# The conv stage of a hybrid decoder layer: the first 1024 tokens in half-width sweeps, and seven tiles of x ahead of the small constants

**Profiler page.** One profiled execution on the slowest core, in us unless ns is written; L12 is line 12 of the kernel. 1 busy time (PEld: TensorE's weight loads), 2 busy tenths in 40 slices (PEclk: granted clock), 3 DMA queues, 4 the chain that ended last, 5 costly groups with the idle time before them and its releaser, 6 DMA issues.

```text
span 1225.4 us, 18756 instructions; the slowest of 8 cores (1205.9 to 1225.4 us)
## 1 busy us (share of the span) xinstructions
PE 963.3 (79%) x6696; PEld 497.2 (41%) x6696; DVE 566.8 (46%) x968; ACT 593.4 (48%) x920; POOL 149.7 (12%) x177
## 2 busy tenths in 40 slices
PE   2798987787978677785583599699998678885897
PEld 1344444345533334342242244355554334343443
DVE  2789956444542343343644566354333513132242
ACT  3577766995546457366565343254652122222211
POOL 4000010001020000000000013210012023222210
PEclk9999988999998789786687599899999879798899
DMA  9921171109412010041001012765376877777842
GB/s 177 190 57 54 35 80 19 18 7 140 62 15 38 1 18 1 1 52 18 1 1 18 1 36 53 95 89 85 53 121 129 165 187 172 173 172 157 186 131 78
DMA packets 99671, 94.52 MB, mean 77 GB/s; under 512 B 6002, under 2 KB 80018, under 8 KB 99580
## 3 DMA queue, kind: packets, MB, share of 16 engines
q0 software_dynamic: 52928, 43.10, 26.6%
q1 hardware_dynamic: 46652, 50.22, 14.0%
HBM read 116.16 MB, written 20.24 MB: 111 GB/s over the span
## 4 chain that ended last, share of the span: by engine, by line
PE 52%; DMA 15%; DVE 11%; ACT 9%; issue 9%; SPq 1%; POOL 1%; DVEq 0%; ACTq 0%; POOLq 0%
PE pp L657 22%; PE pp L1025 8%; PE pp L923 5%; DMA o_ssm_s<-ar 5%; DVE mix L1223 3%; DMA hn<-w_out 3%; DMA ar<-st_ssm 3%; PE pp L850 2%; ACT ar L1881 2%; DMA y_p<-ar 2%; PE pp L784 2%; DMA mix<-x_p 2%; DVE ar L1408 2%; PE pp L780 1%; DVE mix L1422 1%
## 5 line engine op out<-in xcount | busy, mean ns | idle before, releaser
L657 PE MATMUL pp<-hn,ring 128*128 128x512 bf16 (+1 forms) x1760 | 369.0, 361 | 25.0 <-ACT ar L1881 12.3
L657 PEld LDWEIGHTS pp<-hn,ring 128*128 128x128 bf16 x1760 | 153.6, 100 | 196.4 <-issue 50.6
L1223 DVE SCALAR_TENSOR_TENSOR mix<-pp,ar,mix 128x509 f32<-128x509 f32 (+1 forms) x144 | 97.5, 740 | 20.1 <-ACT mix L1699 19.7
L1556 DVE TENSOR_TENSOR ar<-pp,ar 128x512 f32<-128x512 f32 (+1 forms) x34 | 23.2, 690 | 161.2 <-PE pp L1025 158.5
L1025 PE MATMUL pp<-hn,mix 128*128 128x512 bf16 (+1 forms) x420 | 96.7, 382 | 0.0
L508 POOL TENSOR_TENSOR ar<-ar 128x1 f32<-128x1 f32 (+1 forms) x53 | 39.7, 749 | 379.9 <-DVE ar L1563 144.8
L1025 PE MATMUL pp<-ring,mix 128*128 128x512 bf16 (+1 forms) x300 | 83.0, 432 | 0.0
L2008 ACT CAST ar<-ar 128x512 bf16<-128x512 f32 x32 | 19.6, 618 | 118.7 <-DMA ar<-st_ssm 118.7
L501 POOL DMA_DIRECT2D ring<-w_in x27 | 24.0, 894 | 319.8 <-PE pp L657 288.1
L1025 PEld LDWEIGHTS pp<-hn,mix 128*128 128x128 bf16 (+1 forms) x420 | 41.9, 100 | 51.0 <-issue 3.2
L842 PE MATMUL pp<-ar 128*128 128x128 bf16 x128 | 13.8, 273 | 59.5 <-DVE ar L1408 59.5
(11 more groups left out here) (301 smaller groups left out, 1715.6 us busy)
## 6 DMA issues: line engine op xcount, KB each, us to landing
ring<-w_in POOLq DMA_DIRECT2D x27, 512.0 KB, 10.4
mix<-x_p SPq DMA_DIRECT2D x16, 512.0 KB, 7.0
ar<-ck POOLq DMA_DIRECT2D x16, 512.0 KB, 6.0
ar<-x_p SPq DMA_DIRECT2D x16, 512.0 KB, 5.7
ar<-cv POOLq DMA_DIRECT2D x16, 512.0 KB, 8.6
ar<-st_ssm SPq DMA_DIRECT2D x32, 256.0 KB, 4.4
y_p<-ar SPq DMA_DIRECT2D x16, 512.0 KB, 4.4
o_ssm_s<-ar SPq DMA_DIRECT2D x32, 256.0 KB, 6.1
```

The lines of the kernel that those rows point to most:

```text
L657: ins = e.matmul(bank(b)[:, 0:n], w[:, k, (c % 2) * 128:(c % 2) * 128 + 128], hnT[:, k, lo:lo + n], start=k == 0, stop=k == 7)
L1223: e.scalar_tensor_tensor(to, row[:, 0:509 + kk] if q == 0 else row[:, kk:kk + 509], cwc[:, c, 1 + kk:2 + kk], to, ALU.mult, ALU.add).then_ ...
```

**Old kernel.**

- time, median of 3 runs: 1224.55 us (1219.4 to 1229.55)
- the profiled execution's own time: 1226.92 us
- span of its slowest core (core 3): 1225.4 us; the cores 1205.9 to 1225.4
- PE, ACT, DVE busy over the span: 79%, 48%, 46%
- first and last tap on VectorE (L1223): 39.41 us and 164.0 us
- taps of the stage (L1223): 144, 97.5 us busy
- one norm of a tile on VectorE (L1216): 1.28 us
- one copy of a turned tile on ScalarE (L1689): 1.01 us
- DVE busy in 60 to 80 us, 80 to 100, 100 to 120, 120 to 150: 14.8, 19.9, 19.0, 28.8 us
- mean DMA share in 0 to 60 us, 60 to 80 us: 0.91 to 1.13, 0.11

**Task.**

```python
hn = rmsnorm(x, norm_g)
proj = jnp.einsum('btd,de->bte', hn, w_in)
gm_uv, gm_gate, ssm_z, ssm_xbc, ssm_dt, mem_q, mem_gate = jnp.split(proj, SPLIT_POINTS, axis=-1)
...
xp = jnp.concatenate([conv_state, xbc], axis=1)
y = lax.conv_general_dilated(xp, conv_w[:, None, :], window_strides=(1,), padding='VALID',
    dimension_numbers=('NWC', 'WIO', 'NWC'), feature_group_count=CONV_DIM)   # CONV_DIM = 1536
xbc = jax.nn.silu(y + conv_b)
...
dt = jax.nn.softplus(dt_raw + dt_bias)
y, h_new = ssd_scan(xs, dt, a, bm, cm, ssm_state)      # chunks of 128 tokens
y = y * jax.nn.silu(z)
```

**Patch.** The order of the units becomes a list, `UNITS`. For the first two pieces the channel blocks come in halves: six blocks of piece 0, the same six of piece 1, then the other six of piece 0 and of piece 1. Pieces 2 and 3 run as before. Tiles 4 to 7 are squared and normalized at units 0 to 4 and turned behind unit 5; the tables `MEAN_AT` and `TURN_AT` place the others at units 12 and on. The z projections and dt matmuls of pieces 0 and 1 stand together behind unit 23 (four z projections, eight dt groups). In the load queue, tiles 3 to 6 of x stand ahead of the 14 constants, and tile 7 behind them. GpSimd issues weight block xbc 3 and its own constants after the factor of tile 3 and no longer after that of tile 1.

```diff
--- before.py
+++ after.py
@@ -298,6 +298,15 @@
 
         return (0, 512) if q == 0 else (509 * q + 3, 509) if q < 4 else (2039, 9)
 
+
+    UNITS = [(c, q) for half in range(2) for q in range(2) for c in range(6 * half, 6 * half + 6)] + [(c, q) for q in (2, 3) for c in range(12)]
+
+    MEAN_AT = {t: t - 4 if t < 8 else 12 * (t // 4 - 1) + 2 * (t % 4) for t in range(4, 19)}
+    TURN_AT = {t: 5 if t < 8 else MEAN_AT[t] + 5 for t in range(4, 19)}
+
+    def tiles_at(table, u):
+        return [t for t in sorted(table) if table[t] == u]
+
     def width(i):
         return 64 if i == 16 else 128
 
@@ -378,7 +387,8 @@
         rows(2)
         for dst, src in ((ident_f[:, :], c_ident), (cwrow[0:1, :], conv_b), (cwrow[1:5, :], conv_w)):
             e.dma_start(out=dst, in_=src).then_inc(*H.mark("filter"))
-        rows(3)
+        for t in range(3, 7):
+            rows(t)
         for dst, src in ((hv[:, 0:16], dt_bias.partition_broadcast(128)), (hv[:, 16:32], a_log.partition_broadcast(128)),
                          (hv[:, 32:48], d_skip.partition_broadcast(128)), (strow[0:48, :], st_conv),
                          (colrow[0:8, :], ssm_norm_g.rearrange("o (c p) -> (o c) p", c=8)), (colrow[8:16, :], gm_norm_g.rearrange("o (c p) -> (o c) p", c=8)),
@@ -386,7 +396,7 @@
                          (utri, c_utri), (utri_s[0:64, 0:64], c_utri_s), (utri_s[0:64, 64:128], c_utri_s), (same_s[0:64, 0:64], c_same_s), (same_s[0:64, 64:128], c_same_s),
                          (seqm_t[0:64, :], c_seqm_t), (gains_m, mem_norm_g.partition_broadcast(128))):
             e.dma_start(out=dst, in_=src).then_inc(*H.mark("consts"))
-        for t in range(4, 19):
+        for t in range(7, 19):
             rows(t)
 
         sp.wait_ge(*D.at("tail", "cp", 2))
@@ -513,11 +523,11 @@
             root("norm", t, 4 * (t % 3))
             if t == 1:
                 load("xbc", 2)
+            if t == 3:
                 load("xbc", 3)
-                consts()
-            if t == 3:
                 load("xbc", 4)
                 load("xbc", 5)
+                consts()
                 load("z", 0)
                 load("z", 1)
         for kind, n in BLOCKS[5:19]:
@@ -672,17 +682,18 @@
             rows_to_columns(t)
             if t == 2:
                 filter_columns()
-        for q in range(4):
-            for c in range(12):
-                project("xbc", c, q, SEVEN)
-                if c in (5, 7, 9, 11) and 4 * q + 4 + (c - 5) // 2 <= 18:
-                    rows_to_columns(4 * q + 4 + (c - 5) // 2)
-                if (c, q) == (8, 0):
-                    other_columns()
-            for c in range(2):
-                project("z", c, q, SEVEN)
-            for t in range(4 * q, 4 * q + 4):
-                dt_rows(t)
+        for u, (c, q) in enumerate(UNITS):
+            project("xbc", c, q, SEVEN)
+            for t in tiles_at(TURN_AT, u):
+                rows_to_columns(t)
+            if u == 8:
+                other_columns()
+            if u in (23, 35, 47):
+                for qz in {23: (0, 1), 35: (2,), 47: (3,)}[u]:
+                    for cz in range(2):
+                        project("z", cz, qz, SEVEN)
+                    for t in range(4 * qz, 4 * qz + 4):
+                        dt_rows(t)
         dt_rows(16)
         for half in range(2):
             last_rows(half)
@@ -1223,33 +1234,29 @@
             e.scalar_tensor_tensor(to, row[:, 0:509 + kk] if q == 0 else row[:, kk:kk + 509], cwc[:, c, 1 + kk:2 + kk], to, ALU.mult, ALU.add).then_inc(*D.mark(*key))
             return D.last()
 
-        mean(0)
         for t in range(4):
-            if t < 3:
-                mean(t + 1)
+            mean(t)
             norm(t)
         dv.wait_ge(*P.at("setup", "cw"))
         e.tensor_copy(cwc[:, :, 0:5], bank(ps.of("cw"))[:, 0:96].rearrange("p (c k) -> p c k", k=8)[:, :, 0:5]).then_inc(*D.mark("setup", "cw"))
         older = None
-        for q in range(4):
-            for c in range(12):
-                u = q * 12 + c
-                dv.wait_ge(*D.at("setup", "cw"))
-                dv.wait_ge(*A.at("conv", c, q, "begun"))
-                two = tap(c, q, u, 2, "step")
-                if older:
-                    dv.wait_ge(*older[3])
-                    tap(*older[0:3], 0, "conv", older[0], older[1], "acc")
-                dv.wait_ge(*two)
-                older = (c, q, u, tap(c, q, u, 1, "step"))
-                if c in (0, 2, 4, 6) and 4 * q + 4 + c // 2 <= 18:
-                    mean(4 * q + 4 + c // 2)
-                if c in (1, 3, 5, 7) and 4 * q + 4 + c // 2 <= 18:
-                    norm(4 * q + 4 + c // 2)
-                if (c, q) == (8, 0):
-                    other_columns()
-                if (c, q) == (8, 1):
-                    skips()
+        for u, (c, q) in enumerate(UNITS):
+            dv.wait_ge(*D.at("setup", "cw"))
+            dv.wait_ge(*A.at("conv", c, q, "begun"))
+            two = tap(c, q, u, 2, "step")
+            if older:
+                dv.wait_ge(*older[3])
+                tap(*older[0:3], 0, "conv", older[0], older[1], "acc")
+            dv.wait_ge(*two)
+            older = (c, q, u, tap(c, q, u, 1, "step"))
+            for t in tiles_at(MEAN_AT, u - 1):
+                norm(t)
+            for t in tiles_at(MEAN_AT, u):
+                mean(t)
+            if u == 8:
+                other_columns()
+            if u == 20:
+                skips()
         dv.wait_ge(*older[3])
         tap(*older[0:3], 0, "conv", older[0], older[1], "acc")
 
@@ -1690,16 +1697,16 @@
 
         def begin(c, q):
 
-            u = q * 12 + c
+            u = UNITS.index((c, q))
             b = ps.of("xbc", c, q)
             ac.wait_ge(*P.at("proj", "xbc", c, q))
             if u >= 5:
-                ac.wait_ge(*A.at("conv", (u - 5) % 12, (u - 5) // 12, "act"))
+                ac.wait_ge(*A.at("conv", *UNITS[u - 5], "act"))
             ac.wait_ge(*D.at("setup", "cw"))
             e.activation(acc[u % 5][:, 0:given(q)[1]], bank(b)[:, 0:512] if q == 0 else bank(b)[:, 3:512], AF.Identity, bias=cwc[:, c, 0:1], scale=cwc[:, c, 4:5]).then_inc(*A.mark("conv", c, q, "begun"))
 
         def convolved(c, q):
-            u = q * 12 + c
+            u = UNITS.index((c, q))
             lo, n = given(q)
             dst = mixT[:, c, lo:lo + n] if c < 8 else bcT[:, BCI[c], lo:lo + n]
             ac.wait_ge(*D.at("conv", c, q, "acc"))
@@ -1764,20 +1771,19 @@
                     ac.wait_ge(*D.at("gmlp", k // 5, k % 5, "ug"))
                 e.activation(sg[(5 * c + q) % 3][:, 0:n], src, AF.Silu).then_inc(*A.mark("proj", kind, c, q))
 
-        for q in range(4):
-            for c in range(12):
-                u = q * 12 + c
-                if c in (0, 2, 4, 6) and 4 * q + 4 + c // 2 <= 18:
-                    squares(4 * q + 4 + c // 2)
-                begin(c, q)
-                if u >= 3:
-                    convolved((u - 3) % 12, (u - 3) // 12)
-                if c in (6, 8, 10) and 4 * q + 4 + (c - 6) // 2 <= 18:
-                    to_columns(4 * q + 4 + (c - 6) // 2)
-            if q < 3:
-                to_columns(4 * q + 7)
-            for c in range(2):
-                evacuate("z", c, q)
+        for u, (c, q) in enumerate(UNITS):
+            for t in tiles_at(MEAN_AT, u):
+                squares(t)
+            begin(c, q)
+            if u >= 3:
+                convolved(*UNITS[u - 3])
+
+            for t in tiles_at(TURN_AT, u if u in (5, 23, 35, 47) else -1 if u - 1 in (5, 23, 35, 47) else u - 1):
+                to_columns(t)
+            if u in (23, 35, 47):
+                for qz in {23: (0, 1), 35: (2,), 47: (3,)}[u]:
+                    for cz in range(2):
+                        evacuate("z", cz, qz)
         for c in range(9, 12):
             convolved(c, 3)
 
```

**Effect.** The edit cost 0.81% of the run time.

The changed kernel took 1233.22 us (median of 8 runs, 1230.27 to 1235.11) against 1223.41 us for the kernel before, timed beside it. The ratio is 1.0081, 95% interval 1.0056 to 1.0106: 9.8 us slower, inside the forecast range (1217 to 1237) and on the forecast side, but about three times the 3 us of the sum. The ratio goes by executions in the chip's fast state alone; one of the kernel before, 1306.78 us, was in the slow state.

What follows compares the result with a forecast made beforehand. The prediction took the conv stage as bound by VectorE, so the taps' start and VectorE's starving count. It summed 2 us up to unit 12 and 1 us at unit 24: 1224.5 + 3 = 1227.5 us; predicted 1227, range 1217 to 1237.

Steps and rivals of the forecast that it cites:

- the forecast side: Whole kernel: slower than before, 1227 us predicted; chances 0.08 slower by over 1%, 0.86 within 1%, 0.06 faster by over 1%.
- the 3 us of the sum: End of the conv stage: 2 + 1 = 3 us later, passed on about whole by later stages.
- the stage is bound by VectorE's taps: Conv stage, first tap to last: three taps take 2.06 us a unit; VectorE idles only about 7 us in 125.
- the taps start earlier: Start of the conv stage: tile 4 is there in time, so taps start at about 33, 6 us earlier.
- tile 7 takes it back: Units 3 to 12: tile 7, behind the constants, lands at 48 to 50; unit 12 at about 76, not 73.96.
- the 2 us of the sum: Up to unit 12: the part of the 3 us from unit 12 coming at about 76, where it was 73.96.
- the prediction's chain: Ahead of unit 6: turn, copy, a slow unit of 3.57 us and the begin put unit 6 at about 62.5.
- the doubled z and dt work behind unit 23 adds 1 to 2 us: At unit 24: the 1.01 us gap of before grows by 1 to 2 us; counted as 1 in the sum.
- the one up to unit 12: Up to unit 12: the 2 us term, unit 12 at about 76 against 73.96, its 4.01 us gap gone.
- the other one: At unit 24: the term for doubled z and dt work, 1 to 2 us, counted as 1 us in the sum.

**Why the prediction was right in direction and short in size.**

A unit, in what follows, is one block of 128 channels over one piece of 509 tokens; TensorE projects it, ScalarE begins its sum and VectorE adds three taps. A gap is time in which VectorE waits ahead of a unit's first tap.

**The main cause.** The last convolution tap on VectorE ended 8.3 us later (172.2 against 163.9 us, medians of the eight cores), and the kernel took 9.8 us longer. VectorE's work did not change; it idled 25.9 us inside the conv stage on the slowest core, against 7.3 us before, and its start, 9.8 us earlier, pays for only part of that. The new order of the work is what did it, by two roughly equal parts. Piece 1 starts at unit 6 and not at unit 12, and the squares of tile 7 now stand on ScalarE ahead of unit 3 and no longer ahead of unit 6, so VectorE starves at units 3 and 6. And four z projections with eight dt groups stand together behind unit 23, so it starves at units 24 and 25. The new order with the old load orders took 1.0124 of the time of before (interval 1.0063 to 1.0185); the new queue order of x with the old unit order took 0.9984 (0.9956 to 1.0012).

**That the stage is bound by VectorE's taps, and that its start and its gaps decide: right.** From first to last tap, less the gaps inside, VectorE took 117.3 us on the slowest core before (164.0 - 39.4 - 7.3) and 117.4 us after (173.5 - 30.2 - 25.9). Later stages passed the delay on about whole: 8.3 us at the last tap, 9.8 us at the end. What makes up the difference of 1.5 us was not looked into; the span of a single execution differs between cores by more than that.

**That the taps start earlier: right, and larger than said.** The prediction took TensorE's start on unit 0, 28.84 us, as fixed and got a first tap at 33 us. With only the queue order of x changed in the kernel before, the first tap did come at 33.3 us. The changed kernel had it at 29.3 us, 9.8 us earlier than before, because the diff also changes the order on VectorE: `norm(t)` no longer stands behind `mean(t + 1)`, which waits for the next tile. In the timeline of the kernel before (VectorE, core 3), the norms of tiles 2 and 3 (L1216) both follow the mean of tile 3 (L1207):

```profile
22.57 0.15 DVE L1207 TENSOR_SCALAR ar<-ar 128x1 f32<-128x1 f32 x1 [4.62 <-ACT mix L1683]
22.82 1.28 DVE L1216 SCALAR_TENSOR_TENSOR mix<-mix,ar 128x1024 bf16<-128x1024 f32 x1
24.75 1.28 DVE L1216 SCALAR_TENSOR_TENSOR mix<-mix,ar 128x1024 bf16<-128x1024 f32 x1 [0.65 <-POOL ar L508]
```

In the changed kernel (core 5) the norm of tile 2 (L1227, the first row) is done before the mean of tile 3 (L1218), and tile 3's norm begins 2.9 us earlier:

```profile
16.42 1.28 DVE L1227 SCALAR_TENSOR_TENSOR mix<-mix,ar 128x1024 bf16<-128x1024 f32 x1 [0.96 <-PE pp L643]
...
20.80 0.15 DVE L1218 TENSOR_SCALAR ar<-ar 128x1 f32<-128x1 f32 x1 [3.10 <-ACT mix L1690]
...
21.89 1.28 DVE L1227 SCALAR_TENSOR_TENSOR mix<-mix,ar 128x1024 bf16<-128x1024 f32 x1 [0.94 <-POOL ar L518]
```

TensorE then begins unit 0 at 25.58 us. This part of the diff was overlooked in the prediction; it was not run alone, so its 4 us are read from the traces (33.3 against 29.3), not shown by a run of their own. In line with it, the changed kernel with the load orders of before still had its first tap 3.5 us earlier than the kernel before (35.6 against 39.1).

**That tile 7 takes it back: right.** The prediction had it land at 48 to 50 and unit 12 begin at about 76. ScalarE had it at 46.48, VectorE starved 9.24 us ahead of unit 3 and 5.14 us ahead of unit 6, and unit 12 began at 75.3 on the slowest core (73.96 on the slowest core of before); the medians of the cores are 74.4 and 73.9, so the 2 us of the sum were 0.6. Unit 6 came at 61.99, where the prediction had 62.5: it hangs on tile 7, so the extra 4 us of start only lengthened the wait at unit 3. The 5.14 us at unit 6 are what the prediction's chain (the turn of tile 7, its copy, a slow unit 6, the begin) is longer than VectorE's work on unit 5. One reason was off, though: on the slowest core the constants had all been issued by 32.9 us, not 38, and the load of tile 7 still waited until 35.94, for the norm of tile 4 to free its buffer. So it was on six cores; on cores 4 and 7 the load did follow the last constant at once, at 33.7 and 37.9 us. With tile 7 put ahead of the constants the gap at unit 3 fell only from 8.8 to 6.3 us; the larger part is that issue time, and the 8 us of the load. The Trainium skill, page "DMA: Bandwidth & Descriptors", section "Queues, rings and completion order", says that each DMA engine takes the descriptors of one ring in ring order; the traces are in line with that, 10.2 us from issue to use with the constants in front and 7.6 us without (medians of the cores).

**That the doubled z and dt work behind unit 23 adds 1 to 2 us: this is the step that failed.** It added 8.1 us at this place on the slowest core (gaps of 5.28 and 3.81 us against 1.01 us), 7.9 us by the medians of the cores. In the prediction's own sum, 2 us up to unit 12 and 1 us here, what came was 0.6 and 7.9 us, so nearly all of the missing size is here. Two things were mis-sized or missed:

- The work itself. Before, the gap was 1.01 us, so TensorE had no lead left there. Two more z projections and four more dt groups are 4.26 us of TensorE, and the first gap grew by just that, 5.28 - 1.01 = 4.27 us. The prediction gave 1 to 2 us without a working; the gap of before said that nothing was left to hide the work behind.
- A loop through the ring of seven banks. With four z projections, unit 24 and one turned tile between them, unit 25 gets the bank of unit 23. VectorE does a unit's last tap only after the first tap of the next unit, so unit 23's bank came free only after unit 24 had arrived. TensorE stood 2.58 us, then ran unit 25 in 3.4 us at a granted clock of 0.57 of full speed, for the most part at the lower level, 1.2 GHz. On core 1, whose clock stayed at 1.00 through unit 25, the gap was 2.35 us; on the other seven, with 0.51 to 0.66, it was 3.0 to 4.0 us. So the loop costs 2.35 us and the clock up to 1.7 us more. With the last tap of unit 23 put ahead of the wait for unit 24, the second gap vanished on all cores and the last tap came 3.9 us earlier.

**What the grouping gave in return.** The 4.01 us gap ahead of unit 12 vanished, since no z work stands there now. With the z and dt of piece 0 put back behind unit 11, a gap of 3.47 us came back at unit 12, and the last tap was 4.4 us earlier than in the changed kernel. So of the 8.3 us, the grouping is 4.4 us net, and the remaining 3.9 us are what tile 7 and the pause at unit 6 cost beyond the earlier start. (The prediction counts the vanished gap into the time up to unit 12; that is why in its sum nearly the whole delay falls on units 24 and 25.) Tile 7 ahead of the constants gave back 2.4 us, and both together 6.3 us; the last tap was then 2.0 us behind before.

**Was the direction luck?** The sum had the right sign and the range of 1217 to 1237 held, but that range reaches to both sides of no change, so it says little. The sign rests on two terms: the one up to unit 12 (2 us forecast, 0.6 measured) would hardly have shown by itself, and the other one carries the loss.

**What is open.** A kernel that needs tile 7 at unit 6 without starving (a fourth buffer of x, for one) was not tried. Nor was one with the squares of tile 7 behind the begin of unit 5 on ScalarE, the cheapest remedy that the trace suggests: TensorE had units 3 to 5 done by 38.5 us, yet VectorE stood until 48.39. An estimate from core 5: the norm of tile 3 began 2.3 us after its squares (21.89 - 19.55), so that of tile 7 could begin near 48.8 and not at 53.59, and unit 6 would start near 57 and not at 61.99. If that holds, much of what is put down to tile 7 above belongs to this place in ScalarE's program and not to the unit order itself. The new order of GpSimd's loads was never run alone. The timed ratios of the single steps overlap in their intervals; the split of the 8.3 us rests on the timelines of the eight cores of one execution of each kernel.

**What to carry to other kernels.**

Before work is grouped ahead of a bottleneck engine, look at the idle time that this engine already has at that place: where it is above zero, expect the added work to come through whole (here 4.26 us added, 4.27 us of idle time more; at unit 12, with no gap there, 3.47 us of the same 4.26 came through). Then count the ring: if the group wraps the ring of banks onto one that is freed only by work ordered behind the group, there is a loop, and it shows as a second gap just after the first. And a new order of units moves the time at which each input is needed; list the latest input of the first unit that needs it, take its issue time from the later of its place in the queue and the wait that frees its buffer, and look for units that do not need it but stand behind it in an engine's program, as unit 3 did here.

**What the runs showed of the hardware.**

TensorE's granted clock fell after a pause of 2.58 us in a stage in which it was otherwise mostly busy. On core 5 of the changed kernel it worked until 110.3 us, stood still until 112.9, and was then granted 0.57 of full speed over 3.5 us: the chain of waits has the eight 512-column matmuls of unit 25 in one row of 3.36 us,

```profile
108.58 1.76 PE pp L667 x8
...
112.91 3.36 PE pp L667 x8
```

against 1.76 us for unit 24 just before, at a granted clock of 1.00. On core 1 the same pause of 2.58 us was followed by a clock of 1.00, so the same program on eight cores gets different gaps (2.35 to 4.02 us) from the same stop. With tile 7 put ahead of the constants, the pause was again 2.58 us on all cores; five kept 1.00 and had a gap of 2.35 us, and three were granted 0.54 to 0.58.
